# A hybrid decoder step: sixteen tiles of the U table turned in the chunk stage, thirty-two in the query stage

## The edit

`TURN_CHUNK` goes from 8 to 16 and `TURN_QUERY` from 40 to 32. In the chunked scan VectorE turns a tile in each quarter of a chunk, where it did so in every second one; GpSimd stores and loads four tiles per chunk instead of two, through the same two input buffers and one output buffer. The query stage turns 8 tiles fewer. The counts that engines wait for follow: the tiles stored in pairs fill each output buffer 26 times per layer, not 28.

```diff
-TURN_IN, TURN_SAMPLE, TURN_CHUNK, TURN_OUT, TURN_QUERY = 52, 8, 8, 20, 40
+TURN_IN, TURN_SAMPLE, TURN_CHUNK, TURN_OUT, TURN_QUERY = 52, 8, 16, 20, 32
...
                 for c in range(NCH):
-                    for i in range(TURN_SAMPLE + max(2 * c - 1, 0), TURN_SAMPLE + 2 * c + 1):
+                    for i in range(TURN_SAMPLE + max(4 * c - 1, 0), TURN_SAMPLE + 4 * c + 3):
                         store_one(i, chunk_out)
                         if i + 2 < TURN_ONE:
                             load_one(i + 2, chunk_in)
...
                 for b in range(2):
-                    pool.wait_ge(r_st[b], 64 * 28 * (l + 1))
+                    pool.wait_ge(r_st[b], 64 * 26 * (l + 1))
                     apart(pool)
...
                         tt(dec[:, q % 2, :, :], dec[:, q % 2, :, :], sc[:, g:g + 1, :].to_broadcast([128, 4, CH]), ALU.mult).then_inc(ck_m, 1)
-                        if q % 2:
-                            turn_one(TURN_SAMPLE + 2 * c + q // 2, chunk_in, chunk_out)
+                        turn_one(TURN_SAMPLE + 4 * c + q, chunk_in, chunk_out)
                     if c + 1 < NCH:
                         chunk_inputs(c + 1)
```

More of the change, by code:

```diff
@@ L546, in _ @@
                 for b in range(2):
-                    pool.wait_ge(r_st[b], 64 * (l * 28 + TURN_IN // 4))
+                    pool.wait_ge(r_st[b], 64 * (l * 26 + TURN_IN // 4))
                     apart(pool)
@@ L1052, in _ @@
                 for b in range(2):
-                    act.wait_ge(r_st[b], 64 * (l * 28 + TURN_IN // 4))
+                    act.wait_ge(r_st[b], 64 * (l * 26 + TURN_IN // 4))
                     apart(act)
@@ L1284, in turn_early @@
                     dve.wait_ge(r_first[i % 4], 16 * (l * (TURN_IN // 4) + i // 4 + 1))
-                    if i % 2 == 0 and l * 28 + p // 2 > 0:
-                        dve.wait_ge(r_st[p % 2], 64 * (l * 28 + p // 2))
+                    if i % 2 == 0 and l * 26 + p // 2 > 0:
+                        dve.wait_ge(r_st[p % 2], 64 * (l * 26 + p // 2))
                     turn(early_in[i % 4], early_out[p % 2][:, i % 2, :])
@@ L1301, in turn_late @@
                     if i % 2 == 0:
-                        dve.wait_ge(r_st[p % 2], 64 * (l * 28 + TURN_IN // 4 + p // 2))
+                        dve.wait_ge(r_st[p % 2], 64 * (l * 26 + TURN_IN // 4 + p // 2))
                     turn(late_in[i % 2], late_out[p % 2][:, i % 2, :])
@@ L1391, in _ @@
                 for b in range(2):
-                    dve.wait_ge(r_st[b], 64 * (l * 28 + TURN_IN // 4))
+                    dve.wait_ge(r_st[b], 64 * (l * 26 + TURN_IN // 4))
                     apart(dve)
```

## The computation

```python
def peer_ffn(x, wq, keys, u_tab, v_tab):
    ...
        q = (xb @ wq).reshape(tb, PEER_HEADS, 2, PEER_HALF)
        s = jnp.einsum('thcn,hckn->thck', q, keys).astype(jnp.float32)
        s_top, i_top = lax.top_k(s, PEER_TOPK)
        ...
        act = jax.nn.gelu(jnp.einsum('td,ted->te', xb, u_tab[idx]).astype(jnp.float32), approximate=False)
        return jnp.einsum('te,ted->td', (gate * act).astype(xb.dtype), v_tab[idx])

def layer(x, pos, state, w):
    h = rmsnorm(x, n1).astype(x.dtype)
    ...                       # h @ w_in, then SSD, retention and RG-LRU; SSD and retention by chunks
    x = x + mix @ w_out
    x = x + peer_ffn(rmsnorm(x, n2).astype(x.dtype), wq, keys, u_tab, v_tab)
```

## Baseline

| stretch, us from the start | us | PE busy | DVE busy | POOL busy | clock | DMA |
|---|---|---|---|---|---|---|
| chunked scan, 399 to 491 | 92 | 59.87 | 63.77 | 20.84 | 0.81 | 0.42 |
| mixer's end and output projection, 491 to 652 | 161 | 140.90 | 87.70 | 43.77 | 0.95 | 0.59 |
| query projection, 652 to 789 | 137 | 133.57 | 47.60 | 59.07 | 0.98 | 0.91 |
| dense products, first part, 789 to 1250 | 461 | 427.60 | 428.74 | 148.54 | 0.96 | 0.81 |
| whole span | 4135.9 | 3845.6 | 2677.1 | 1667.2 | | |

### One profiled run, no edit

How to read it: one execution, slowest core, us unless ns; L and a number is a source line. 1 busy time by engine, 2 the same in 40 slices (tenths; PEclk the granted TensorE clock), 3 DMA queues, 4 the chain that set the end, 5 groups by cost and what they waited for, 6 DMA issues and landing times. The chain is left out here.

```text
span 4135.9 us, 45120 instructions
## 1 busy us (share of the span) xinstructions
PE 3845.6 (93%) x16358; PEld 2909.2 (70%) x16358; DVE 2677.1 (65%) x5461; ACT 634.9 (15%) x1113; POOL 1667.2 (40%) x1942
## 2 busy tenths in 40 slices
PE   7998699998999998999999987999889999989997
PEld 6887578754556666888878875886555566578886
DVE  4744653499999973454567447435999999734544
ACT  1201510111113320000012025001111133100000
POOL 2432223323334454666434321332333344546662
PEclk9998899999999999999999988999999999999998
DMA  6977368968888998999879762887788899989995
GB/s 227 341 277 269 99 225 293 315 249 282 309 298 314 381 391 323 371 374 370 299 251 336 273 231 69 289 301 258 288 281 312 294 337 369 399 332 368 377 364 215
DMA packets 406352, 1235.63 MB, mean 299 GB/s; under 512 B 43936, under 2 KB 125952, under 8 KB 405488
## 3 DMA queue, kind: packets, MB, share of 16 engines
q0 software_dynamic: 205472, 703.21, 47.0%
q1 hardware_dynamic: 146736, 482.78, 32.2%
q10 hardware_dynamic: 53952, 47.19, 3.5%
HBM read 995.63 MB, written 237.39 MB: 298 GB/s over the span
## 5 line engine op out<-in xcount | busy, mean ns | idle before, releaser
L930 PE MATMUL PS<-hT,AR 128*128 128x392 f32 x4096 | 1388.0, 499 | 32.5 <-ACT AR L1191 28.4
L930 PEld LDWEIGHTS PS<-hT,AR 128*128 128x128 f32 x4096 | 784.4, 193 | 598.1 <-ACT AR L1191 29.0
L971 PE MATMUL PS<-AR 128*128 128x264 f32 x4096 | 922.8, 388 | 33.3 <-DMA AR<-v_tab 33.3
L971 PEld LDWEIGHTS PS<-AR 128*128 128x128 f32 x4096 | 781.7, 191 | 174.4 <-issue 25.3
L694 PE MATMUL PS<-hT,ring 128*128 128x260 f32 x3840 | 860.9, 387 | 16.0 <-DVE hT L1258 10.2
L694 PEld LDWEIGHTS PS<-hT,ring 128*128 128x128 f32 x3840 | 736.1, 192 | 133.9 <-issue 11.8
L613 POOL DMA_INDIRECT AR<-v_tab,AR x312 | 343.8, 1102 | 576.9 <-DVE AR L1644 513.1
L1280 DVE STREAM_TRANSPOSE AR<-AR 128x1024 f32<-128x1024 f32 x228 | 278.8, 1237 | 432.6 <-DMA AR<-u_tab 299.7
L1675 DVE TENSOR_TENSOR AR<-AR 128x264 f32<-128x264 f32 x256 | 93.9, 428 | 505.9 <-DMA AR<-hidden 505.9
L1644 DVE SCALAR_TENSOR_TENSOR AR<-AR 128x1024 f32<-128x1024 f32 x308 | 395.2, 1283 | 23.9 <-DMA AR<-v_tab,AR 6.6
L613 POOL DMA_INDIRECT ring<-v_tab,AR x200 | 224.9, 1125 | 410.3 <-DVE AR L1644 383.5
(11 more groups left out here) (257 smaller groups left out, 3179.0 us busy)
## 6 DMA issues: line engine op xcount, KB each, us to landing
AR<-u_tab SPq DMA_DIRECT2D x64, 2048.0 KB, 12.6
AR<-v_tab SPq DMA_DIRECT2D x64, 2048.0 KB, 12.4
AR<-u_tab POOLq DMA_DIRECT2D x248, 512.0 KB, 6.5
u_rows<-AR POOLq DMA_DIRECT2D x448, 256.0 KB, 6.2
ring<-w SPq DMA_DIRECT2D x152, 512.0 KB, 6.6
hidden<-AR SPq DMA_DIRECT2D x64, 784.0 KB, 14.9
gates<-AR ACTq DMA_DIRECT2D x12, 2816.0 KB, 33.9
AR<-gates SPq DMA_DIRECT2D x64, 528.0 KB, 13.9
```

Source lines behind the costliest of these rows:

```text
L930: last = mm(PS[:, i % 4, 0:SIDE], U[j % 2][:, e, k, :], hT[:, k, T - SIDE:T], start=(k == 0), stop=(k == KT - 1))
L971: last = mm(PS[:, d, 0:DENSE], V[b][:, e, d * 128:(d + 1) * 128], W[b][:, e, :], start=(i == 0 and e == 0), stop=(i == NTG - 1 and e == TG ...
```

## On the chip

Slower: a run takes 0.51% more time than it did.

The changed kernel takes 4156.9 us, the median of 16 runs (4142.02 to 4167.12); the kernel before took 4136.59 us in 16 runs beside them. The ratio is 1.0051, with a 95% interval of 1.0038 to 1.0065: a small slowdown of 20 us. The profiled execution has a span of 4155.3 us.

A forecast was written before the change was run, and what follows sets the result against it. VectorE, one step after another, was taken to bound the chunk stage. 52 us lost there less 30 us won back gave 22 us a layer, 44 for two, lowered to about 39: 4175 us, range 4148 to 4208.

The forecast's parts named there:

- Bound of the scan: Chunked scan: VectorE bounds it one step after another, TensorE waits for its products; added time lies ahead of everything following.
- the chunk term: Chunked scan: a chunk takes 36.3 us against 22.95, so 13.4 us more, about 52 us for four chunks.
- I take 7.5 us as the shortest distance of two turns: Chunked scan: with one output buffer, turns follow each other no closer than 7.5 us, three such distances per chunk.
- The gap to the next chunk's first turn: Chunked scan: from the turn in a chunk's last quarter to the next chunk's first turn, 13.8 us.
- The lowering from 44 to 39 us: Whole kernel: stores may land somewhat sooner than 7.5 us, so the two-layer slowdown was cut to about 39 us.
- The gain in the dense products: After the query stage: eight fewer turns start the choice of experts 30.5 us earlier, removing 30 us of TensorE's lateness.
- The way named to no slowdown: Scan turns follow at 6.3 us, costing 37 us a layer; all 35 us of waits go; about 4140 us; within 0.5%: 0.17.
- The sum: Per layer: 52 us lost in the scan less 30 us won later, net 22 us, 44 us for two layers.

The follow-up runs named there:

- The chunk half alone: Against the kernel before: TURN_CHUNK from 8 to 16, a turn in each quarter of a chunk, while the query stage keeps its 40 turns; 4221.98 us, ratio 1.0229.

## Looking back

### Why the prediction was right in direction and too high

**The main cause.** The kernel got 20 us slower because eight more tiles a layer in the chunked scan made VectorE wait for stores: there is one output buffer, and a turn in each quarter of a chunk has to wait until the turn before it has been stored. These waits rose from 1.2 to 46.1 us in the first layer, and the stretch from the scan's first product to the scores of the queries grew by 41.4 us. The eight fewer turns in the query stage gave back 29.7 us a layer, by letting VectorE choose the experts earlier. The chunk half alone made the kernel 87 us slower (ratio 1.0229). With a second output buffer in the scan the store waits fell to 3.6 us, the stretch was 23.7 us shorter, and the whole change was 32 us faster than the kernel before (0.993) instead of 20 us slower.

**Bound of the scan: right in the main.** The prediction said that VectorE, one step after another, bounds the scan, and that its delay lies ahead of everything else. Before the change that was not so at every step: VectorE itself waited 14.1 us of the scan for ScalarE, and the new waits for stores took the place of these. The forecast compared whole lengths of a chunk, before and after, and these hold such waits already, so its sum does not suffer. With the chunk half alone, 41.5 us a layer appeared up to the scores and the dense products gave none of it back.

**Size of the chunk term: too high.** The step that failed was "I take 7.5 us as the shortest distance of two turns". It came from a single wait in the kernel before, 7.52 us behind the turn ahead of it. The twelve distances of the changed kernel's first layer are 5.98 to 7.42 us, 6.46 in the mean: nine lie at 5.98 to 6.52 and three at 7.10 to 7.42, so the one sample was one of the long ones, which come back in a quarter of the cases. In it 3.66 us passed from the end of the last issue (433.38 + 2.33) to the next turn at 439.37, against 2.43 us in the changed kernel's distance taken apart below. 12 x 1.04 = 12.5 us a layer were too much, which more than covers the miss: 52 us forecast, 41.4 measured. The gap to the next chunk's first turn, forecast at 13.8 us, was 13.6 to 13.7. A sum from the parts would have been nearer, and the trace of the kernel before had them, in GpSimd's timeline and in the list of its transfers (399 to 532 us; KB each, median us from issue to landing):

```profile
433.38 2.33 POOL L510 DMA_DIRECT2D u_rows<-hT  x4 [12.26 <-DVE hT L1280]
...
463.85 2.19 POOL L510 DMA_DIRECT2D u_rows<-hT  x4 [4.87 <-DVE hT L1280]
```

```profile
u_rows<-hT POOLq DMA_DIRECT2D x32, 128.0 KB, 2.7
```

The turn at 462.32 takes 1.24, GpSimd starts 0.29 later and issues four stores in 2.19, about 0.55 each, and the last lands 2.7 after its issue began, or about 2.15 after it ended: 5.9 us, an estimate. One distance taken apart in the changed kernel gives 6.15 us (1.25 + 0.29 + 2.18 + 2.43). The lowering from 44 to 39 us for that doubt went the right way and not far enough.

**The gain in the dense products: the source right, the size in part by luck.** 30 us a layer was forecast, from eight turns at 3.8 us and from TensorE's waits for the choice (33 us). Measured were 29.7 us in the first layer and 31.3 in the second. The choice began 33 us earlier against the scores (8.7 us after them instead of 41.7). With 30 us of idle arithmetic put ahead of the choice, and no transfer added, the kernel took 4211.95 us and the stretch from the scores to the results was again as long as before the change (820.5 us; 821.4 before). But the forecast was that 30 us of TensorE's waits for the gates' transposes and for ScalarE's eviction would go, and only 22.6 of these 35.3 us went (23.6 with a third, smaller wait, 39.3 to 15.7). Nearly all of the rest, 5.9 us a layer, is shorter matmul time at a higher granted clock, told below, which the prediction did not have. So the 29.7 us hit the forecast of 30 by the sum of a smaller term and a missing one.

**The way named to no slowdown.** The prediction also priced a case in which the turns follow at 6.3 us, the scan costs 37 us a layer, all 35 us of waits go, and the time is about 4140 us. Its distance was the better one (6.46 measured), and 41.4 us is nearer to 37 than to 52. It did not come to 4140 us because the gain was 29.7 us and not 35: 12.7 us of the waits stayed.

**The sum.** 41.4 - 29.7 = 11.7 us in the first layer and 10.2 in the second, 22 for both, near the 20 us measured; forecast were 22 a layer. Both terms are far larger than their difference, so an error of a fifth in one of them halved the result. That the slowdown still lay above 0.5% was close: the ratio is 1.0051, and its interval reaches down to 1.0038.

### What to carry to other kernels

Work that is moved into another stage must be priced with its buffers there: with one output buffer the period is the operation plus issue plus landing (here 6.46 us in the mean for 1.24 us of work), and an engine that works in program order carries that wait into everything behind it. A single wait in the old trace shows one sample of that period, and it can be one of the long ones; add the period's parts up from several rows. If a move pays at its source (here 30 us a layer) and costs at its goal, look first for a second buffer there: the same move then won 32 us.

### What the hardware showed that was not expected

A wait of TensorE cost more than its own length. Windows of the kernel before around its longest wait for the choice (954 to 967 us): length, busy time of PE, PEld, DVE, ACT and POOL with instructions, granted clock, DMA share, GB/s.

```profile
954.00:967.00 13.00, 0.00 (x0) 0.00 (x0) 12.68 (x14) 0.98 (x3) 1.90 (x3) 0.60 0.88 321
967.00:972.00 5.00, 4.98 (x13) 3.02 (x14) 4.74 (x14) 0.39 (x1) 2.10 (x3) 0.66 0.70 225
972.00:990.00 18.00, 18.00 (x56) 10.38 (x55) 17.48 (x74) 1.68 (x5) 7.26 (x8) 1.00 0.66 208
```

The granted clock was 0.60 over the stretch in which TensorE stood still, 0.66 over the next 5 us of full work, and then 1.00. Over both layers the 4096 dense matmuls of the U table took, before and after the change:

```profile
L930 PE MATMUL PS<-hT,AR 128*128 128x392 f32 x4096 | 1388.0, 499 | 32.5 <-ACT AR L1191 28.4
```

```profile
L930 PE MATMUL PS<-hT,AR 128*128 128x392 f32 x4096 | 1376.2, 496 | 9.5 <-ACT AR L1191 5.4
```

That is 11.8 us, or 5.9 a layer, beside the 23.6 us of waits: 29.5 of the 29.7 us. The granted clock moved the same way: in the first part of the first layer's dense products it was 0.96 before (789 to 1300 us) and 0.98 after (829 to 1311 us), with 473.6 and 469.1 us of TensorE's time for all but the same number of matmuls (1455 and 1459). With the choice made late again the matmuls of the U table took 1388.5 us. The Trainium skill ("TensorE: Matmul & The Clock Gate", Part 1) says that the array's clock has two levels, 1.2 and 2.4 GHz, and goes by how busy TensorE has lately been; by that 1.00 in these rows is the level of 2.4 GHz, and 0.66, which lies between 0.50 and 1.00, is a mean of both, which fits them.

In the scan the same 466 matmuls took 59.87 us at a granted clock of 0.81 before (399 to 491 us) and 66.91 us at 0.73 after (399 to 526 us). TensorE also stood waiting for VectorE's products longer between them, 49.8 us against 22.0 (L791 and L823); that this is why the matmuls grew is likely, but no run separates it. There VectorE sets the pace, and the account above closes without it.
